# Sample tile in two stacked passes, query rotary on GpSimd, attention blocks reordered, one bank of turned probabilities emptied by VectorE

**Profile.** How to read it: one execution, slowest core, us unless ns; L and a number is a source line. 1 busy time by engine, 2 the same in 40 slices (tenths; PEclk the granted TensorE clock), 3 DMA queues, 4 the chain that set the end, 5 groups by cost and what they waited for, 6 DMA issues and landing times.

```text
span 2420.6 us, 36140 instructions
## 1 busy us (share of the span) xinstructions
PE 2273.4 (94%) x14396; PEld 2030.3 (84%) x14396; DVE 1685.9 (70%) x2092; ACT 983.2 (41%) x1773; POOL 720.7 (30%) x396
## 2 busy tenths in 40 slices
PE   7999899799999999999999998987999999999997
PEld 7997676699999998787799876767999999987875
DVE  1569757777777776787536797486777777767666
ACT  2226644543444344343312366354344334443332
POOL 1110144434443440220311102344443444302201
PEclk9999999899999999999999998898999999999999
DMA  5411245122222225666452213541222222355762
GB/s 147 98 45 42 61 154 160 44 82 65 72 82 83 73 63 183 242 207 204 151 130 45 55 37 100 141 154 45 65 73 82 73 70 76 101 220 191 242 205 88
DMA packets 207975, 269.52 MB, mean 111 GB/s; under 512 B 31952, under 2 KB 166584, under 8 KB 207736
## 3 DMA queue, kind: packets, MB, share of 16 engines
q1 hardware_dynamic: 207808, 267.21, 36.2%
HBM read 217.39 MB, written 46.13 MB: 109 GB/s over the span
## 4 chain that ended last, share of the span: by engine, by line
PE 56%; DVE 20%; ACT 6%; DMA 5%; issue 5%; POOL 5%; SPq 3%; DVEq 0%; ACTq 0%; POOLq 0%
PE ps L2029 21%; PE ps L1748 15%; PE ps L1712 8%; PE ps L1970 4%; DMA wblk<-in_w_up 3%; POOL bl L716 2%; SPq L529 2%; DVE rl L1387 2%; DMA wrow<-in_w_down 1%; DVE bnst L1215 1%; POOL wblk L724 1%; PE ps L1773 1%; ACT bh L908 1%; DVE nmr L1230 1%; DVE bl L1319 1%
## 5 line engine op out<-in xcount | busy, mean ns | idle before, releaser
L2029 PE MATMUL ps<-bt,bh 128*128 128x272 f32 x3520 | 598.3, 293 | 31.2 <-issue 20.8
L2029 PEld LDWEIGHTS ps<-bt,bh 128*128 128x128 f32 x3520 | 503.6, 191 | 38.5 <-issue 26.2
L908 ACT ACTIVATE bh<-wblk 128x512 fp32r<-128x512 f32 x308 | 183.7, 624 | 545.8 <-POOL wblk L728 237.9
L2029 PE MATMUL ps<-bt,bl 128*128 128x272 f32 x1760 | 367.9, 291 | 0.0
L1319 DVE TENSOR_TENSOR bl<-wblk,bh 128x512 fp32r<-128x512 f32 x210 | 165.4, 804 | 185.6 <-ACT bh L908 185.6
L2029 PEld LDWEIGHTS ps<-bt,bl 128*128 128x128 f32 x1760 | 279.1, 191 | 0.0
L716 POOL TENSOR_TENSOR bl<-wblk,bh 128x512 fp32r<-128x512 f32 x98 | 168.0, 1718 | 311.8 <-ACT bh L908 311.8
L1748 PE MATMUL ps<-rh,ah 128*128 128x512 f32 (+1 forms) x792 | 246.1, 392 | 10.9 <-DVE rzd L1206 6.8
L2029 PE MATMUL ps<-ba,bh 128*128 128x272 f32 x1408 | 237.6, 291 | 9.1 <-POOL bl L716 4.1
L1748 PE MATMUL ps<-rh,al 128*128 128x512 f32 (+1 forms) x792 | 244.3, 390 | 0.0
L1748 PE MATMUL ps<-rl,ah 128*128 128x512 f32 (+1 forms) x792 | 243.9, 389 | 0.0
(11 more groups left out here) (223 smaller groups left out, 4142.9 us busy)
## 6 DMA issues: line engine op xcount, KB each, us to landing
wrow<-in_w_down SPq DMA_DIRECT2D x132, 512.0 KB, 4.3
wblk<-in_w_up SPq DMA_DIRECT2D x88, 512.0 KB, 5.2
a_scr<-hg SPq DMA_DIRECT2D x44, 552.0 KB, 3.5
araw<-a_scr SPq DMA_DIRECT2D x88, 192.0 KB, 4.3
wrow<-in_w_out SPq DMA_DIRECT2D x48, 256.0 KB, 5.5
wrow<-in_w_out SPq DMA_DIRECT2D x24, 512.0 KB, 3.4
wraw<-in_w_in SPq DMA_DIRECT2D x10, 1024.0 KB, 6.3
z_scr<-rzc SPq DMA_DIRECT2D x16, 512.0 KB, 3.4
```

What stands on the lines that cost most here:

```text
L908: act.activation(bh[b][:], block_of(f, b), ACT.Copy).then_inc(S["u_hi"], 1)
L2029: e = nc.tensor.matmul(out[:, n, :], lhs, rhs[:, HW_ // 2 * n:HW_ // 2 * n + HW_ // 2], start=(k == 0 and m == 0), stop=(k == HK - 1 and m ...
```

**Starting point.**

| what | before |
|---|---|
| median of three runs | 2421.26 us |
| the profiled execution's own time | 2422.34 us |
| its span | 2420.6 us |
| mean granted TensorE clock | 0.975 of full |
| TensorE busy | 2273.4 us (94%) |
| VectorE busy | 1685.9 us (70%) |
| ScalarE busy | 983.2 us (41%) |
| GpSimd busy | 720.7 us (30%) |
| chain that ended last, by engine | PE 56%, DVE 20%, ACT 6%, DMA 5%, issue 5%, POOL 5%, SPq 3% |

**Task.**

```python
h = x @ w_in                                   # 1024 -> 1792 columns
z_u, z_v = gelu(h[:, :512]), layer_norm(gelu(h[:, 512:1024]))
q, k, v = rotary(h[:, 1024:1536]), rotary(h[:, 1536:1664]), h[:, 1664:]
gmlp = z_u * (tril(w_spatial) @ z_v + b_spatial)        # chunks of 128 positions, 8 heads
attn = sink_attention(q, k_band, v_band)                # 8 query heads on 2 kv heads, window 128,
                                                        # blocks of 128 queries against 256 keys
x = layer_norm(ALPHA * x + concat(gmlp, attn) @ w_out)
up = x @ w_up                                           # 1024 -> 5632
x = layer_norm(ALPHA * x + (gelu(conv(up)_g) * conv(up)_u) @ w_down)   # 2816 -> 1024
```

**Modification.** Output and down projection: for tile 8 the low half of the 64 tokens is put beside the high half, so that one 128-column stationary operand holds both; two passes (by the weight's high part and by its low part) replace three. The product then includes low by low. The two halves of the PSUM rows are added by a second VectorE operation in `joined_rz`.

Attention: `keys` (the rotary of the keys) moves from behind the `gm` loop into it, at block 5. The rotary of the queries moves from VectorE (`pre`) to GpSimd (`rotate`). The copies `kring` and `vst` go; TensorE reads keys and values from `hT`. VectorE empties bank 5 of the turned probabilities (`p_evac`), ScalarE only bank 4. The last gelu and the last gate come behind the last block, and one `z_u` chunk moves into the last block.

```diff
-ZC = [2, 1, 2, 1, 2, 1, 1, 0]
+ZC = [2, 1, 1, 2, 1, 1, 1, 1]
@@ m_part: place of the low half
+            q, col = (0, col + NS * low) if t0 == NB else (8 * low, col)
@@ GpSimd
+            def rotate(l, b):
+                n, p = l * NB + b, b % 2
+                cols = slice(b * P, b * P + P)
+                if b == 0:
+                    pool.wait_ge(S["in_ev"], l * NZ + 10)
+                    pool.wait_ge(S["cs_landed"], 32 * (l + 1))
+                    pool.wait_ge(S["k_rot"], 3 * (l + 1))
+                if b >= 2:
+                    pool.wait_ge(S["pe_s"], 2 * (n - 2) + 2)
+                pool.tensor_tensor(qr[p][:], hT[:, T_Q:T_Q + 4, cols], cosT[:, cols].unsqueeze(1).to_broadcast([P, 4, P]), ALU.mult)\
+                    .then_inc(S["q_rot"], 1)
+                pool.wait_ge(S[f"q_sw{p}"], (l * (5 - p) + b // 2 + 1) * 64)
+                pool.tensor_tensor(swq[p][:], swq[p][:], sinT[:, cols].unsqueeze(1).to_broadcast([P, 4, P]), ALU.mult).then_inc(S["q_rot"], 1)
+                pool.wait_ge(S["q_rot"], 3 * n + 2)
+                pool.tensor_tensor(qr[p][:], qr[p][:], swq[p][:], ALU.add).then_inc(S["q_rot"], 1)
...
-                for j in range(5, INT):
+                for j in range(5, INT - 3):
                     lo_in(l, j)
-                for c in range(OUTU):
+                rotate(l, 0)
+                lo_in(l, INT - 3)
+                for b in range(1, 3):
+                    rotate(l, b)
+                lo_in(l, INT - 2)
+                for b in range(3, 5):
+                    rotate(l, b)
+                lo_in(l, INT - 1)
+                for b in range(5, 7):
+                    rotate(l, b)
+                lo_out(l, 0)
+                rotate(l, NB - 1)
+                for c in range(1, OUTU):
                     lo_out(l, c)
@@ ScalarE, end of block b
-                        for sl in range(2):
-                            k = 4 * n + 2 * hf + sl
-                            act.wait_ge(S["pe_tr"], k + 1)
...
-                    if b in (2, 6):
-                        zu_gelu(b // 4)
+                        act.wait_ge(S["pe_tr"], 4 * n + 2 * hf + 1)
+                        src = ps[:, 4, :].rearrange("p (k c) -> p k c", k=2)
...
+                    if b == 2:
+                        zu_gelu(0)
                 m_hi(l, 0)
                 o_evac(NB - 1)
+                zu_gelu(1)
                 m_hi(l, 1)
@@ VectorE, joined_rz
+                if t == NB:
+                    e.then_inc(S["ln_s"], 1)
+                    dve.wait_ge(S["ln_s"], 2 * l + which + 1)
+                    e = dve.scalar_tensor_tensor(out=r, in0=r, scalar=1.0, in1=ps[q:2 * q, 2 * i:2 * i + 2, :], op0=ALU.mult, op1=ALU.add)
@@ VectorE, attention
                 for b in range(NB):
                     n = l * NB + b
+                    if b:
+                        p_evac(b - 1, 0)
                     softmax_in(b, 0)
+                    if b:
+                        p_evac(b - 1, 1)
                     softmax_in(b, 1)
...
-                    if b < NB - 1:
-                        pre(b + 1)
-                    if b in (3, 7):
-                        gate(b // 4)
+                    if b == 3:
+                        gate(0)
                     softmax_out(b, 0)
                     softmax_out(b, 1)
+                p_evac(NB - 1, 0)
+                p_evac(NB - 1, 1)
                 m_lo(l, 0)
...
+                gate(1)
                 m_lo(l, 1)
@@ TensorE
-                                                 kring[o:o + 64, :, :], start=True, stop=True)
+                                                 hT[o:o + 64, T_K, k0:k0 + 2 * P], start=True, stop=True)
...
+                pe.wait_ge(S["g_dve"], (l + 1) * (NB + 1) * GM_V)
                 values_in(0)
+                pe.wait_ge(S["k_rot"], 3 * (l + 1))
...
-                            out_part(g, i, kk, 0, right, start=(kk == 0))
-                            e = out_part(g, i, kk, 1, right)
+                            e = out_part(g, i, kk, 0, right, start=(kk == 0))
+                            if C3[g][i] < NB:
+                                e = out_part(g, i, kk, 1, right)
...
+                    pairs = ((lh_, rh_), (lh_, rl_), (ll_, rh_)) if 3 * g + i < NB else ((lh_, rh_), (lh_, rl_))
+                    return six(i, pairs, k == 0, k == FT - 1)
```

More of the change, by code:

```diff
@@ L251, in trunk @@
         sinT = at("sinT", [P, T], a_off + 4352)
-        kring = at("kring", [P, 2, P], a_off + 8704)
         vring = at("vring", [P, 2, P], a_off + 9728)
@@ L255, in trunk @@
         swq = [at(f"swq{i}", [P, 4, P], a_off + 14848 + 2048 * i) for i in range(2)]
-        vst = at("vst", [P, P], a_off + 18944)
         swk = at("swk", [P, T], a_off + 8704)
@@ L309, in trunk @@
                   "par_ev wt_tr wt_ev wt_ok wa_landed0 wa_landed1 w_hi w_lo in_done in_ev zu_ev zu_gelu gated "
-                  "g_dve g_pe g_act gv_out k_sw k_rot q_sw0 q_sw1 a_pre a_sm a_max a_m a_neg a_vr a_exp a_den a_rd a_nrm "
-                  "a_ptev a_oev pe_vtr pe_s pe_tr pe_pv kv_tr kv_ev kv_out kvc_landed s_pe s_dve s_act s_out c_out pad_ok "
+                  "g_dve g_pe g_act gv_out k_sw k_rot q_sw0 q_sw1 q_rot a_sm a_max a_m a_neg a_vr a_exp a_den a_rd a_nrm "
+                  "a_ptev a_ptdv a_oev pe_vtr pe_s pe_tr pe_pv kv_tr kv_ev kv_out kvc_landed s_pe s_dve s_act s_out c_out pad_ok "
                   "m_hi m_lo wc_landed0 wc_landed1 wc_landed2 wc_landed3 c_hused c_used c_done rz_landed0 rz_landed1 rz_landed2 "
-                  "ln_r ln_bn ln_ag ln_sd ln_rs ln_nm ln_z z_tr xf_ev xf_dv z_out0 z_out1 z_out2 t_sum xo_hi xo_lo "
+                  "ln_r ln_s ln_bn ln_ag ln_sd ln_rs ln_nm ln_z z_tr xf_ev xf_dv z_out0 z_out1 z_out2 t_sum xo_hi xo_lo "
                   "wu_landed0 wu_landed1 u_hi u_lop u_lov u_sum u_p snap_g up_mv up_in "
@@ L360, in m_part @@
             k0, k1, t0, t1 = M_OPS[op]
-            q = 8 * low
             row, col = M_AT[t0]
+            q, col = (0, col + NS * low) if t0 == NB else (8 * low, col)
             return mrow[:, row + q + k0:row + q + k1, col:col + tokens(t0) * (t1 - t0)]
@@ L366, in m_tile @@
             row, col = M_AT[t]
-            return mrow[:, row + 8 * low + k, col:col + tokens(t)]
+            return mrow[:, row + 8 * low + k, col:col + P]
         def block_of(f, b):
@@ L593, in swap_q @@
                     if b >= 2:
-                        sp.wait_ge(S["a_pre"], (l * NB + b - 2) * 5 + 5)
+                        sp.wait_ge(S["q_rot"], 3 * (l * NB + b - 2) + 3)
                     for qd in range(4):
@@ L1059, in body @@
                     for hf in range(2):
-                        for sl in range(2):
-                            k = 4 * n + 2 * hf + sl
-                            act.wait_ge(S["pe_tr"], k + 1)
-                            src = ps[:, 4 + sl, :].rearrange("p (k c) -> p k c", k=2)
-                            dst = pTb[:, sl, :, :].rearrange("p (k f j) q -> p k f (j q)", k=2, f=2)[:, :, hf, :]
-                            act.activation(dst, src, ACT.Copy).then_inc(S["a_ptev"], 1)
-                    if b in (2, 6):
-                        zu_gelu(b // 4)
+                        act.wait_ge(S["pe_tr"], 4 * n + 2 * hf + 1)
+                        src = ps[:, 4, :].rearrange("p (k c) -> p k c", k=2)
+                        dst = pTb[:, 0, :, :].rearrange("p (k f j) q -> p k f (j q)", k=2, f=2)[:, :, hf, :]
+                        act.activation(dst, src, ACT.Copy).then_inc(S["a_ptev"], 1)
+                    if b == 2:
+                        zu_gelu(0)
                 m_hi(l, 0)
                 o_evac(NB - 1)
+                zu_gelu(1)
                 m_hi(l, 1)
@@ L1205, in joined_rz @@
                     dve.wait_ge(S["c_done"], c_n(l, t) + 1)
-                dve.scalar_tensor_tensor(out=rz[0:q, :].rearrange("p (b n) -> p b n", n=512), in0=rz[0:q, :].rearrange("p (b n) -> p b n", n=512),
-                                         scalar=ALPHA, in1=ps[0:q, 2 * i:2 * i + 2, :], op0=ALU.mult, op1=ALU.add).then_inc(S["ln_r"], 1)
+                r = rz[0:q, :].rearrange("p (b n) -> p b n", n=512)
+                e = dve.scalar_tensor_tensor(out=r, in0=r, scalar=ALPHA, in1=ps[0:q, 2 * i:2 * i + 2, :], op0=ALU.mult, op1=ALU.add)
+                if t == NB:
+                    e.then_inc(S["ln_s"], 1)
+                    dve.wait_ge(S["ln_s"], 2 * l + which + 1)
+                    e = dve.scalar_tensor_tensor(out=r, in0=r, scalar=1.0, in1=ps[q:2 * q, 2 * i:2 * i + 2, :], op0=ALU.mult, op1=ALU.add)
+                e.then_inc(S["ln_r"], 1)
             def moments(l, which, t):
@@ L1396, in act_lo @@
                     dve.tensor_tensor(al[d % 3][:, 0:2 * P], araw[d % 4][:, 0:2 * P], ah[d % 3][:, 0:2 * P].bitcast(F32), ALU.subtract)
-                    dve.tensor_tensor(al[d % 3][:, 2 * P:2 * P + NS].rearrange("p (b t) -> p b t", t=DS), samples_of(araw[d % 4]),
```

(64 more changed lines are left out.)

**Estimate beforehand.** TensorE was taken to limit the down and output projections, TensorE and VectorE together attention. From 2421 us, 24 saved in projections and 10 in attention gave 2387 us, 8 times in 10 within 2370 to 2404.

**After the run.** Run time went up by 1.1%.

The changed kernel took 2448.97 us (median of four runs, 2447.84 to 2450.71) against 2421.86 us before: a ratio of 1.0113, 95% interval 1.0097 to 1.0129. It is slower by 27 us.

What follows compares the result with a forecast made beforehand.

Steps and rivals of the forecast that it cites:

- Attention was to save 10 us: Attention loop: VectorE loses the query rotary, the last gelu leaves the chain, against GpSimd stretching VectorE; 5 us saved per layer.
- Two passes for tile 8: Down and output projections: 60 matmuls of 0.222 us fewer per layer, 26.6 us in both, less 3 us for added sums.
- VectorE gains two emptyings of about 0.6 us.: Attention block: VectorE's added load, set against about 2.3 us lost with the query rotary and two small copies.
- If most rotaries collide, VectorE loses what it was relieved of.: Attention: GpSimd rotaries, three operations of 1.2 us or more a block, stretch VectorE's SBUF operations, such as normalising 1.23 to 3.37.
- The last gelu: Attention: 2.0 us on the chain plus its table load were to leave the chain.
- The strongest way to the other side: Attention: each GpSimd rotary stalls VectorE 3.6 us in sixteen blocks, 58 us lost, about 2437 us; chance of slower 0.04.

**Why the prediction was wrong.**

2387 us was forecast, with 2370 to 2404 as the range, and the kernel took 2449.0 us; it was to be faster and is 27 us slower. Attention was to save 10 us; the kernel before with the two passes of tile 8 alone took 2407.8 us, so all the rest of the change cost 41.2 us.

The main cause is that VectorE empties bank 5 of the turned probabilities (the second of two PSUM banks of transposed probabilities) from a place in its order where GpSimd's new rotary holds it up each time. With ScalarE emptying both banks and everything else of the change kept, the kernel took 2397.3 us: 51.7 us less, and 24 us less in each layer's attention loop. Emptying by VectorE costs 7.9 us when VectorE rotates the queries and 51.7 us when GpSimd does. The second emptying stands behind VectorE's masking, maximum and two four-column operations; the last of these grows from 0.16 to 1.16 us while GpSimd's rotary runs, which is released by the scores that TensorE has just finished. TensorE then waits 2.06 instead of 1.07 us for the emptying. In the block read, the granted clock behind the longer wait was 0.55 instead of 1.00, and the values' matmuls took 3.39 instead of 1.94 us. A block with one chunk lasted 15.2 us with the collision and 12.8 us without it in the same trace, and 11.05 us with ScalarE emptying.

In layer 0 five blocks show the wait of 2.06 us, four of them with values of 3.0 to 3.4 us, and two show 1.07 us. Against ScalarE emptying, the five blocks were 19.5 us longer together and the two 3.5 us, and the last block's values took another 1.3 us (3.27 instead of 1.96 us, with no rotary near): these are the 24.3 us between the two loops. The longer wait has a low clock behind it in seven of ten cases in the two layers, so the low clock belongs to the price, but no run takes its share apart from that of the wait. Nor was an emptying by VectorE at an earlier place of its order run, ahead of the maximum and the four-column operations.

Point by point:

- Two passes for tile 8 were to save 24 us net. The mechanism is right, the size was not: alone on the kernel before they saved 13.3 us. In the trace the projections and what lies between them gave back 21.8 of the 26.6 us counted from matmuls; in the last down group TensorE waited 2.4 us for VectorE's operand work, the tail grew by 2.2 us, and the attention loops, untouched, were 5 us longer in that execution. The forecast took TensorE to be the only limit in every group of three tiles.
- "VectorE gains two emptyings of about 0.6 us." The duration was near (0.69 us), and this was the step that failed: the emptying was booked as VectorE's load and set off against the rotary it lost, when it is a link between TensorE's transposes and TensorE's values. What counts is what stands ahead of it in VectorE's order. ScalarE, which had time, had done it with no wait of TensorE ahead of the values but 0.7 us in the last block.
- "If most rotaries collide, VectorE loses what it was relieved of." Collisions were priced by the length of VectorE's large operations. They hit a 0.16 us operation instead. One microsecond there went with 2.4 us for the block read, the rest being values at a lower granted clock. Without VectorE's emptying the rotary on GpSimd was a gain of 17.6 us (2414.9 to 2397.3 us), more than the whole 10 us put down for attention.
- The last gelu was said to leave the chain. It only moved, and the gate with it: the gate stands in VectorE's order ahead of the samples' first operations, and TensorE waited 7.2 us for those inside the output projection. With gelu, gate and the list of `z_u` chunks put back, the stretch from the transpose of the last keys to the transposes of the cached keys was 7.9 and 8.0 us shorter in the two layers, and the kernel took 2425.6 us, 23.4 us less than changed; 15.9 us of that are located. This is a second cause of the loss, and the prediction had no term for it.
- The strongest way to the other side, 2437 us, had GpSimd stall VectorE for 3.6 us a block; it did not have TensorE's wait for a VectorE result, nor the clock, and still lay 12 us under the measured time.

The sum by the runs: 2421.1 us before, -13.3 for two passes; +7.1 for the rest of the new order (early keys, dropped copies, late gate, new chunk list) with VectorE rotating and ScalarE emptying; -17.6 for the rotary on GpSimd; +51.7 for the emptying on VectorE gives 2449.0. The +7.1 us is a difference of two runs. Read between the same marks in their traces (7.5 us in these executions), the attention loops were 18.3 us shorter, the stretches of sample work behind them, where the late gate stands, 16.2 us longer, and the rest 9.6 us longer, most of it in layer 0 between the sample work and the next loop; what lengthened that rest is not shown. The kernel with ScalarE emptying both banks and the gelu and gate early was not run; the long stretches of sample work (17.7 and 18.3 us) are in the 2397.3 us too, so some of that time might still be had.

**What to carry to other kernels.**

Moving an operation to another engine is priced by where it comes in that engine's order and by who waits for its result, more than by its duration: here 0.69 us of copy, done twice a block, cost 4.2 us in a block with the collision and the low clock, and 1.7 us in one without. When GpSimd is released by the same event as a chain of short VectorE operations, look at the short operations: here one of 0.16 us lasted 1.16 us beside a GpSimd operation of 1.26 us. Two parts of a change that are harmless or good alone can be bad together, so undo them singly and in pairs before giving one of them the blame.

**What the runs showed of the hardware.**

- A VectorE operation of 128x4 with two operands in SBUF lasted 1.16 instead of 0.16 us while a 128x512 GpSimd operation of 1.26 us ran. Masking from PSUM (1213 ns on average against 1221 before) and copies from PSUM (686 ns against 688 with the rotary on VectorE) were not stretched in the same loop.
- A wait of 2.06 to 2.08 us in front of the values was followed by a granted clock of 0.50 to 0.63 and values of 3.0 to 3.7 us in seven of ten blocks, and by 1.00 and 1.94 us in three. Behind a wait of 1.07 us the clock was 1.00 where it was read, in the changed kernel and in the one with the rotary on VectorE. With the rotary on VectorE, or with bank 5 emptied by VectorE in the kernel before, all waits ahead of the values but those of the last blocks were about 1.07 us, and no values matmul lasted over 645 ns (longest in the changed kernel: 1116).
